# Encoder kernel: key copies on ScalarE, outputs turned in two parts, flag and root table read earlier, other banks for the first tile

## What was changed

Five edits. `REST_BANKS` gives layer 0's first tile banks 4 and 5 in place of 0 and 1, and its first unit is split on ScalarE and VectorE between the first and the second pair of x copies. The copies of the latent heads' turned keys go from VectorE to ScalarE, ahead of the job loop, and TensorE issues the scores of job 0 ahead of the last group of key transposes. The scaling by `o_r` stands one turn of VectorE's loop earlier, behind the output of that turn. The turning of the outputs is cut in two halves on all three engines, the second behind unit 16 on TensorE and behind units 18 and 19 on the other two. ScalarE loads the root table and reads the flag ahead of its last two copies. The same edits in VectorE's `turn` and `turn_x` are left out below.

```diff
@@ -419,6 +419,7 @@
                                                             sem("scatter_added"))
 
 
+        REST_BANKS = ((4, 5), (0, 1))
         GATHER_BANKS = (3, 4, 7, 1)
         SCATTER_BANKS = (3, 4, 7, 6)
...
@@ -643,18 +644,18 @@
 
                 chain(sc.activation(spare[:, 0:1], eps_t[:, 0:1], ACT.Sqrt))
 
-            def turn(l):
-
-                for g in range(4):
+            def turn(l, half):
+
+                for g in range(2 * half, 2 * half + 2):
                     sc.wait_ge(turned, 4 * l + g + 1)
                     t, half = g % 2, g // 2
                     sc.activation(oT_hi[half][:, :, t * P:(t + 1) * P],
                                   bank[g].rearrange("p (c t) -> p c t", c=4), ACT.Copy,
                                   scale=sub_col(l) if half == 0 else 1.0).then_inc(tT_hi, 1)
 
-            def turn_x(k, half):
-
-                for b in range(2 * half, 2 * half + 2):
+            def turn_x(k, half, parts=range(2)):
+
+                for b in [2 * half + n for n in parts]:
                     sc.wait_ge(x_turned, 4 * k + b + 1)
                     for c in range(2 * b, 2 * b + 2):
                         ins = sc.activation(hT_hi[:, c, :], bank[b][:, c % 2 * S:(c % 2 + 1) * S], ACT.Copy,
...
@@ -671,7 +672,7 @@
                 sc.wait_ge(unit_used, place.used(3))
                 sc.wait_ge(r_ready, 2 * l + 1)
                 for t in range(TOKS):
-                    ins = sc.activation(rest[:, t, :], bank[t][:, 0:REST], ACT.Copy, scale=norm_r[:, t:t + 1])
+                    ins = sc.activation(rest[:, t, :], bank[REST_BANKS[l][t]][:, 0:REST], ACT.Copy, scale=norm_r[:, t:t + 1])
                 ins.then_inc(v_copied, 1)
                 sc.wait_ge(v_copied, 2 * l + 1)
                 for t in range(TOKS):
...
@@ -718,6 +719,10 @@
                     sc.wait_ge(ml_turned, 4 * l + g + 1)
                     sc.activation(qT_ml[0:ML_QK, 2 * g:2 * g + 2, :], bank[2 + g][0:ML_QK, :].rearrange("p (h t) -> p h t", h=2),
                                   ACT.Copy, scale=ML_QK ** -0.5).then_inc(ml_qT, 1)
+                for g in range(2):
+                    sc.wait_ge(ml_turned, 4 * l + 3 + g)
+                    sc.activation(kT_ml[0:ML_QK, 2 * g:2 * g + 2, :], bank[4 + g][0:ML_QK, :].rearrange("p (h t) -> p h t", h=2),
+                                  ACT.Copy).then_inc(ml_kT, 1)
                 base = JOBS * l
                 for i in range(JOBS + 3):
                     j = i
...
@@ -745,8 +750,10 @@
                         if j == DA_JOBS - 1:
                             chain(ins)
                             sc.activation(o_sd[:, :, :], o_sq[:, :, :], ACT.Sqrt, bias=eps_t[:, 1:2]).then_inc(o_sd_ready, 1)
-                turn(l)
-                high(place, range(18, 24))
+                turn(l, 0)
+                high(place, range(18, 20))
+                turn(l, 1)
+                high(place, range(20, 24))
                 nxt = (Place, ExpertPlace)[l](UNIT0[l] + LAYER_UNITS, TILE0[l] + LAYER_TILES)
                 high(nxt, range(3))
                 turn_x(2 * l + 1, 0)
...
@@ -792,8 +799,9 @@
                              norm_w.rearrange("l (c p) -> (l c) p", p=P)).then_inc(few_rows_loaded, 16)
                 at += rows
             sc.wait_ge(gains_ready, 1)
-            turn_x(0, 0)
+            turn_x(0, 0, [0])
             high(Place(0, 0), [0], REST)
+            turn_x(0, 0, [1])
             turn_x(0, 1)
             high(Place(0, 0), range(1, 4), REST)
             high(Place(0, 0), [4, 5])
...
@@ -839,7 +847,13 @@
                     sc.wait_ge(h_ready, ROUTED_H + 2 * half + t + 1)
                     sc.activation(h_hi[:, t, part], h[:, t, part], ACT.Copy, scale=norm_r[:, t:t + 1]).then_inc(h_hi_ready, 1)
 
+            def load_flag():
+
+                sc.wait_ge(flag_ready, 1)
+                return sc.value_load(over_i[0:1, 0:1], min_val=0, max_val=1)
+
             def experts(unit0, tile0, fb0, tok0, e0):
+                flags = []
 
                 def gather_out(p, part):
 
@@ -913,6 +927,9 @@
                             change(p * PAIR + n, nxt, p + 1 if n == PAIR - 1 else None)
                         else:
                             high(nxt, [-1])
+                            root_table()
+                            if e0 == 0:
+                                flags.append(load_flag())
                             y_out_last()
 
                 first = ExpertPlace(unit0, tile0)
@@ -932,6 +949,7 @@
                         pair(p, ExpertPlace(unit0, tile0, e=p), True)
                 p = EXPERTS // PAIR - 1
                 pair(p, first.plus(p * PAIR * EXPERT_UNITS, p * PAIR * EXPERT_TILES), False)
+                return flags[0] if flags else None
 
             def ending(e0):
 
...
@@ -949,16 +967,12 @@
                     left = h[:, t, 0:512]
                     sc.activation(left, left, ACT.Copy, scale=norm_r[:, t:t + 1]).then_inc(left_done, 1)
 
-            experts(MOE_UNIT, MOE_TILE, DENSE_STEPS, DENSE_STEPS * TOKS, 0)
-            root_table()
-            sc.wait_ge(flag_ready, 1)
-            some_over = sc.value_load(over_i[0:1, 0:1], min_val=0, max_val=1)
+            some_over = experts(MOE_UNIT, MOE_TILE, DENSE_STEPS, DENSE_STEPS * TOKS, 0)
             with sc.If(some_over == 0):
                 ending(0)
             with sc.Else():
                 experts(MOE_UNIT + EXPERTS * EXPERT_UNITS, MOE_TILE + EXPERTS * EXPERT_TILES,
                         DENSE_STEPS + EXPERTS * STEPS, DENSE_STEPS * TOKS + EXPERTS * STEPS, EXPERTS)
-                root_table()
                 ending(EXPERTS)
 
 
...
@@ -1123,18 +1137,12 @@
                     ve.wait_ge(da_turned, 4 * l + 3 + g)
                     ve.tensor_copy(kT_da[:, 2 * g:2 * g + 2, :],
                                    bank[6 + g].rearrange("p (h t) -> p h t", h=2)).then_inc(da_kT, 1)
-                def keys_ml(g):
-                    ve.wait_ge(ml_turned, 4 * l + 3 + g)
-                    ve.tensor_copy(kT_ml[0:ML_QK, 2 * g:2 * g + 2, :],
-                                   bank[4 + g][0:ML_QK, :].rearrange("p (h t) -> p h t", h=2)).then_inc(ml_kT, 1)
                 base = JOBS * l
                 for i in range(JOBS + 4):
                     j = i
                     if j < JOBS:
                         ve.wait_ge(scored, base + j + 1)
                         ve.tensor_reduce(neg_max[:, j, :], scores[j % 2], AX.X, ALU.max, negate=True).then_inc(max_ready, 1)
-                    if i < 2:
-                        keys_ml(i)
                     j = i - 1
                     if 0 <= j < JOBS:
                         ve.wait_ge(probs_ready, base + j + 1)
@@ -1150,13 +1158,6 @@
                                                           scalar=mix_coef[:, j:j + 1], in1=probs[j % 2][:, 0, :],
                                                           op0=ALU.mult, op1=ALU.add)
                         ins.then_inc(mix_ready, 1)
-                    if i == JOBS + 2:
-                        ve.wait_ge(o_sd_ready, l + 1)
-                        chain(ve.reciprocal(o_r[:, :, :], o_sd[:, :, :]))
-                        for t in range(TOKS):
-                            o = h[:, t, 0:DA_HEADS * P].rearrange("p (h c) -> p h c", c=P)
-                            ve.tensor_tensor(o, o, o_r[:, t, :].unsqueeze(2).to_broadcast([P, DA_HEADS, P]),
-                                             ALU.mult).then_inc(h_ready, 1)
                     j = i - 4
                     if 0 <= j < JOBS:
                         ve.wait_ge(pv_ready, base + j + 1)
@@ -1171,8 +1172,17 @@
                                 ins = ve.tensor_scalar(h[:, t, col:col + P], bank[6 + j % 2][:, c * P:(c + 1) * P],
                                                        row_inv[:, j, c:c + 1], None, ALU.mult)
                         ins.then_inc(o_ready, 1)
-                turn(l)
-                low(place, range(18, 24))
+                    if i == JOBS + 1:
+                        ve.wait_ge(o_sd_ready, l + 1)
+                        chain(ve.reciprocal(o_r[:, :, :], o_sd[:, :, :]))
+                        for t in range(TOKS):
+                            o = h[:, t, 0:DA_HEADS * P].rearrange("p (h c) -> p h c", c=P)
+                            ve.tensor_tensor(o, o, o_r[:, t, :].unsqueeze(2).to_broadcast([P, DA_HEADS, P]),
+                                             ALU.mult).then_inc(h_ready, 1)
+                turn(l, 0)
+                low(place, range(18, 20))
+                turn(l, 1)
+                low(place, range(20, 24))
                 nxt = (Place, ExpertPlace)[l](UNIT0[l] + LAYER_UNITS, TILE0[l] + LAYER_TILES)
                 low(nxt, [0])
                 for n in range(2):
...
@@ -1537,7 +1548,7 @@
                     if g_since is not None:
                         pe.wait_ge(g_ready, g_since + (2 * u + 2))
                     if x_since is not None:
```

(62 more changed lines are left out.)

## The program it belongs to

```python
for l in range(DEPTH):
    h = rmsnorm(x, norm_mix[l])
    proj = h @ w_in[l]
    da_q, da_k, da_v, c_q, c_kv, k_rope = jnp.split(proj, IN_SPLITS, axis=-1)
    ...
    o_da = diff_attention(da_q, da_k, da_v, lam)      # 4 heads, two softmaxes each
    o_da = rmsnorm(o_da, da_subln[l], SUBLN_EPS) * (1.0 - lambda_init)
    ...
    o_ml = softmax_attention(q, k, v_ml, MLA_QK_DIM ** -0.5)   # 4 heads
    ...
    x = x + jnp.concatenate([o_da, o_ml], axis=-1) @ w_out[l]
    h = rmsnorm(x, norm_ffn[l])
    x = x + (swiglu(h, ...) if l % 2 == 0 else moe_swiglu(h, ...))
return rmsnorm(x, norm_final)
```

## Baseline

| | |
|---|---|
| median of 3 runs | 1414.9 us |
| the profiled execution's own time | 1417.26 us |
| its span | 1415.5 us |
| TensorE busy | 1385.7 us (98%) |
| VectorE busy | 1154.8 us (82%) |
| ScalarE busy | 997.4 us (70%) |
| mean granted TensorE clock | 0.991 |
| chain that ended last | TensorE 95%, VectorE 3%, ScalarE 2% |

### Profiler output for the unedited kernel

How to read it: one execution, slowest core, us unless ns; L and a number is a source line. 1 busy time by engine, 2 the same in 40 slices (tenths; PEclk the granted TensorE clock), 3 DMA queues, 4 the chain that set the end, 5 groups by cost and what they waited for, 6 DMA issues and landing times.

```text
span 1415.5 us, 18442 instructions
## 1 busy us (share of the span) xinstructions
PE 1385.7 (98%) x6505; PEld 1151.6 (81%) x6505; DVE 1154.8 (82%) x1351; ACT 997.4 (70%) x1279; POOL 1.6 (0%) x13
## 2 busy tenths in 40 slices
PE   8999999999899999999999999999999999999996
PEld 7777888887688888888888888888888888888885
DVE  6774645458687998997999899799999979999996
ACT  7375444344758787877888788788878878777875
POOL 0000000000000000000000000000000000000000
PEclk9999999999999999999999999999999999999998
DMA  9324555355168999998999899899989989998970
GB/s 333 126 68 172 185 198 181 119 192 198 53 238 319 401 368 350 373 384 319 345 384 378 330 394 377 328 336 393 377 332 395 376 294 373 393 378 325 389 275 32
DMA packets 153425, 416.98 MB, mean 295 GB/s; under 512 B 4575, under 2 KB 9229, under 8 KB 145421
## 3 DMA queue, kind: packets, MB, share of 16 engines
q1 hardware_dynamic: 153276, 416.10, 78.9%
q10 hardware_dynamic: 80, 0.02, 0.0%
HBM read 415.05 MB, written 1.05 MB: 294 GB/s over the span
## 4 chain that ended last, share of the span: by engine, by line
PE 95%; DVE 3%; ACT 2%; issue 1%; DMA 0%; ACTq 0%; DVEq 0%
PE psum L1518 29%; PE psum L1520 29%; PE psum L1519 29%; PE psum L1741 2%; PE psum L1829 1%; PE psum L1701 1%; PE psum L1727 1%; PE psum L1898 0%; PE psum L1897 0%; DVE neg_max L1135 0%; DVE t_lo L1037 0%; DVE w_lo L983 0%; PE psum L1608 0%; PE psum L1659 0%; PE psum L1649 0%
## 5 line engine op out<-in xcount | busy, mean ns | idle before, releaser
L983 DVE TENSOR_TENSOR w_lo<-raw,w_hi 128x1024 fp32r<-128x1024 f32 (+2 forms) x454 | 528.1, 1209 | 88.7 <-ACT w_hi L622 84.9
L622 ACT ACTIVATE w_hi<-raw 128x1024 fp32r<-128x1024 f32 (+2 forms) x454 | 462.3, 1051 | 130.3 <-PE psum L1520 125.6
L983 DVE TENSOR_TENSOR w_lo<-arena,w_hi 128x1024 fp32r<-128x1024 f32 x336 | 392.6, 1223 | 29.7 <-ACT w_hi L622 26.9
L622 ACT ACTIVATE w_hi<-arena 128x1024 fp32r<-128x1024 f32 x336 | 345.5, 1059 | 46.5 <-PE psum L1520 44.2
L1518 PE MATMUL psum<-w_hi,g_hi 128*128 128x512 f32 x936 | 370.4, 396 | 1.8 <-DVE g_hi L1026 1.8
L1519 PE MATMUL psum<-w_lo,g_hi 128*128 128x512 f32 x936 | 364.5, 389 | 0.0
L1520 PE MATMUL psum<-w_hi,g_lo 128*128 128x512 f32 x896 | 349.3, 390 | 0.0
L1518 PE MATMUL psum<-w_hi,y_hi 128*128 128x512 f32 x560 | 219.0, 391 | 0.0
L1520 PE MATMUL psum<-w_hi,y_lo 128*128 128x512 f32 x560 | 218.2, 390 | 0.0
L1519 PE MATMUL psum<-w_lo,y_hi 128*128 128x512 f32 x560 | 218.0, 389 | 0.0
L1518 PEld LDWEIGHTS psum<-w_hi,g_hi 128*128 128x128 f32 x936 | 176.4, 188 | 37.5 <-DVE g_hi L1026 2.3
(11 more groups left out here) (224 smaller groups left out, 890.7 us busy)
## 6 DMA issues: line engine op xcount, KB each, us to landing
raw<-in_moe_w_gate SPq DMA_DIRECT2D x28, 2048.0 KB, 9.7
raw<-in_moe_w_up SPq DMA_DIRECT2D x28, 2048.0 KB, 9.9
arena<-in_moe_w_up SPq DMA_DIRECT2D x28, 2048.0 KB, 9.9
arena<-in_moe_w_down SPq DMA_DIRECT2D x28, 2048.0 KB, 9.5
arena<-in_moe_w_gate SPq DMA_DIRECT2D x28, 2048.0 KB, 9.9
raw<-in_moe_w_down SPq DMA_DIRECT2D x28, 2048.0 KB, 9.5
raw<-in_w_in SPq DMA_DIRECT2D x6, 2048.0 KB, 12.7
raw<-in_ffn_w_gate SPq DMA_DIRECT2D x5, 2048.0 KB, 7.8
```

The source lines that it names most:

```text
L622: sc.activation(dst, src, ACT.Copy).then_inc(hi_ready, 1)
L983: ve.tensor_tensor(lo, src, hi, ALU.subtract).then_inc(lo_ready, 1)
```

## Timing with the edit

About level: a run takes 0.40% more time than it did.

The changed kernel took 1422.26 us (median of 4 runs, 1416.82 to 1424.16), the kernel before 1414.3 us (4 runs). The ratio is 1.0040, with a 95% interval of 1.0022 to 1.0058: slower. Two later sets of the same kernel, of 12 runs each beside more runs of the kernel before, gave 1.0004 (0.9992 to 1.0015) and 1.0027 (1.0014 to 1.0040). So the sign is a small loss, and its size differs from set to set by more than these intervals say.

What follows compares the result with a forecast made beforehand. TensorE, busy 1385.7 of 1415.5 us, was taken to set the time. Terms of -0.8, -0.85, +0.3, +1.9 and -0.85 sum to -0.3; with -0.8 for the clock, 1413.8 us, range 1410.8 to 1416.2.

Steps and rivals of the forecast that it cites:

- The split: Turned outputs, both layers: second eight transposes move behind unit 0 onto busy TensorE, the gap doesn't close: +1.9 us.
- The rival: Gap before the output projection brings the lower clock on; with +1.9 and no opening gain, 1417.5 us; slower 0.05.
- The clock: Lower clock of 1.2 GHz just after the opening gap: some may not come with a shorter gap, -0.8 us expected.
- The opening: Weight unit 0 split after two x copies instead of four: TensorE starts sooner if its weights are in, -0.8 us.
- The key copies: Attention, key copies moved to ScalarE: layer 0's mix sooner, -0.85 us; layer 1's Exp table load ends later, +0.3.
- The ending: End of kernel: table load and flag's read taken ahead, so the last square comes sooner, -0.85 us.
- the -0.3 of the sum: Sum of the terms for opening, both layers' attention, turned outputs and end, before the clock's expected -0.8 us.

Runs made afterwards that it cites:

- the short filler: Changed kernel with six small matmuls in TensorE's gap between the first eight transposes and unit 16, both layers: 1417.46 us, ratio 1.0005 to the kernel before.

## Afterwards

### Why the prediction was wrong

The forecast was 1413.8 us, with 1410.8 to 1416.2 as range and 0.05 on slower. The first set gave 1422.26, a ratio of 1.0040. The main cause of the loss is the split of the turned outputs. With it undone alone the kernel took 1412.53 us, a ratio of 0.9980 to the kernel before, and with it alone added to the kernel before 1418.53 us against 1415.38, a ratio of 1.0031.

- **The split, said to cost 1.9 us: right as far as it goes, and too small.** It was read as half of the 1.91 us of transposes in each layer, moved from a gap that another wait keeps open onto the busy engine. The traces show 0.92 us twice, 1.84. What was left out of the sum is what the longer gap does to the clock: TensorE idles 1.79 us instead of 0.91 ahead of its dense work. With the opening undone, the trace shows the clock at 0.50 behind that gap in layer 1, where matmuls took 0.63 us for 0.39 and 1.5 us were lost. Six small matmuls put into the gap took the kernel from 1418.97 to 1417.46 us at the median (1.0027 to 1.0005 against the kernel before), and its mean clock over all runs from 0.9913 to 0.9937. With the split alone added to the kernel before, that clock fell from 0.9933 to 0.9909. The prediction held this only as its way to a slower kernel, at 1417.5 us, and gave slower a chance of 0.05. That is the step that failed: the split was priced as moved work alone, and the lower clock that came with its longer gap stood at nothing in the sum. The rival's mechanism holds in part. The traces show the lower clock right behind the gap three times in twelve, at about 1.5 us each, so on average this is under 1 us for two layers (an estimate from these traces); the rest of the clock's loss lies in other stages, the routing above all.
- **The clock, counted as a gain of 0.8 us: wrong in kind.** It was taken that a shorter opening gap gives some low clock back. In the first trace the opening did run at full clock, and so did two other stages that had been low; the routing stage, whose code didn't change, then ran low from 419.3 to 429.5 us and lost 2.0 us. In a later execution of the same kernel the first multiplications took 0.55 us each, where full clock takes 0.35. Over the first four runs the span went from 1415.0 to 1422.3 us as the mean clock went from 0.993 to 0.986. The lower clock is a spread of some us on every run of this kernel, and not a term that the opening gap carries. The Trainium skill, "TensorE: Matmul & The Clock Gate", Part 1, says that the gate's timing runs freely and doesn't reset when a kernel starts, so that the same kernel differs between runs. The two executions of the changed kernel, with 0.35 and 0.55 us at the start, agree with it.
- **The opening, -0.8 us: missed.** The condition on it, that the weights are in, didn't quite hold: ScalarE waited 0.40 us for them. TensorE then waits 0.79 us for the low part of unit 1, since ScalarE and VectorE still make the same copies before it. From the first copy of x to the end of the first stage the traces at full clock take 36.92 to 37.08 us with the new order and 37.10 with the old one. With the first multiplications at the lower clock it is 37.29 to 37.86 us against 37.61 and 37.80. So any gain is well below the 0.8. With the opening undone the kernel took 1420.1 us against the changed kernel's 1416.59 on the same chip, more than any gain in these traces; its mean clock was lower too (0.990 against 0.993), and why stays open.
- **The key copies, -0.85 in layer 0 and +0.3 in layer 1: about right.** At one low stretch each, layer 0's attention took 31.70 us with the copies on ScalarE, and 32.21 to 32.38 without; layer 1's took 33.16 us against 32.70, as its 1.28 us Exp load now ends behind the copies and TensorE waits 2.38 us for 1.41. With them undone the time was 1416.77 us, and the changed kernel's 1416.59 beside it. The Trainium skill, "ScalarE: Activation LUTs", What ACT_TABLE_LOAD costs, gives about 1283 ns for such a load, and the trace's 1.28 us agrees.
- **The ending, -0.85: about right.** The load and the flag's read went into idle time. Counted from the first add of the last expert's rows, the last square starts 0.88 us sooner, and the stages to the end took 0.66 us less. The step of `o_r` one turn earlier in VectorE's loop changes no order of its instructions.

At equal clocks the parts come to about 1.0 us of loss (1.84 of the split and 0.46 in layer 1's attention, less 0.5 to 0.7 in layer 0's and 0.66 at the end), instead of the -0.3 of the sum. A second estimate, span times granted clock averaged over all runs of a set, puts the changed kernel 1.8 and 1.4 us above the kernel before in its two later sets, the split alone at 1.5, and the changed kernel without the split at 0.3.

The three sets of the changed kernel measured 0.6, 3 and 8 us of loss at the median. The 8 us of the first is in good part a draw: three of its four executions took over 1422 us, and only three of the 24 of the later sets did. The miss is no draw, as the later medians, 1416.59 and 1418.97 us, lie above the range too. That the split adds 1.3 to 3.0 us by the clock, beyond the 1.84, rests on two comparisons, by medians and by means: the short filler (1.5 and 2.8 us) and the split alone (3.15 and 4.8 us, less the 1.84). Why the routing stage stays low three times as long in the changed kernel, in each of its three traces, stays open.

### What to carry to other kernels

Work that sits in a gap which another wait keeps open is free; moving it behind the wait makes it cost in full and leaves the gap longer, so look first at what ends the gap. On a kernel whose TensorE is 98% busy, compare the low-clock stretches of two traces before any stage is called faster or slower, and pair stages that have the same ones. At the start of an execution check the durations of equal matmuls too, not the clock column alone. Where runs spread by several us with the mean clock, four runs and one trace are too few: time a part alone and the part undone, and compare the mean clocks of all runs.

### What the runs showed of the hardware

- The clock fell after a gap of 1.78 us between dense stretches (layer 1 with the opening undone), and in other runs, after the same gap, it didn't.
- In the changed kernel it stayed at 0.50 from 423 to 427 us with TensorE busy 4.00 of 4.00 us, in a stretch of small matmuls. Keeping the engine issuing didn't bring the clock back there.
- A matmul of 128 columns in plain float32 is two records of 0.12 us: twelve took 2.84 us, and six 1.50 us.
- The clock column can read 1.00 at the start of an execution while the matmuls run at the lower level: 0.55 us for 128x416 until 14 us in one trace of the changed kernel, and 0.35 in another.
